# Hybrid attention and state-space layer: the causal mask inside the row maximum, y products ahead of the fourth score block

**Profiler page.** One profiled execution on the slowest core, in us unless ns is written; L12 is line 12 of the kernel. 1 busy time (PEld: TensorE's weight loads), 2 busy tenths in 40 slices (PEclk: granted clock), 3 DMA queues, 4 the chain that ended last, 5 costly groups with the idle time before them and its releaser, 6 DMA issues.

```text
span 511.1 us, 12864 instructions
## 1 busy us (share of the span) xinstructions
PE 495.5 (97%) x5014; PEld 442.1 (87%) x5014; DVE 352.4 (69%) x768; ACT 292.8 (57%) x612; POOL 79.5 (16%) x100
## 2 busy tenths in 40 slices
PE   8999999999999999999999999999999999999993
PEld 7999999899999999999999865766666699999992
DVE  4843659695557675554532598699998899997643
ACT  6643412216347276553634986688986879664531
POOL 1321000000001010000000133234454302100620
PEclk9999999999999999999999999999999999999998
DMA  8642123239799999989987243663534577889712
GB/s 258 250 162 87 64 62 102 91 101 328 259 326 265 329 297 294 311 295 317 298 273 253 38 109 90 216 148 111 149 83 165 212 262 242 269 269 377 258 56 83
DMA packets 58222, 104.25 MB, mean 204 GB/s; under 512 B 7481, under 2 KB 27490, under 8 KB 58034
## 3 DMA queue, kind: packets, MB, share of 16 engines
q1 hardware_dynamic: 58162, 103.43, 61.9%
HBM read 95.75 MB, written 7.76 MB: 203 GB/s over the span
## 4 chain that ended last, share of the span: by engine, by line
PE 78%; DVE 10%; ACT 6%; issue 3%; SPq 2%; DMA 1%; ACTq 0%; DVEq 0%
PE pm L1727 17%; PE pm L1728 16%; PE pm L1729 16%; PE px L1825 3%; PE px L2025 3%; PE pm L2012 3%; PE px L1850 3%; PE pm L2044 3%; DVE w_lo L1036 2%; DVE u L1128 1%; PE px L1988 1%; PE pm L1991 1%; DMA w_raw<-in_w_in 1%; PE pm L2036 1%; PE px L2027 1%
## 5 line engine op out<-in xcount | busy, mean ns | idle before, releaser
L1727 PE MATMUL pm<-xw_hi,w_lo 128*128 128x260 f32 x544 | 158.3, 291 | 1.1 <-DVE w_lo L1207 0.9
L1728 PE MATMUL pm<-xw_lo,w_hi 128*128 128x260 f32 x544 | 153.8, 283 | 0.0
L1729 PE MATMUL pm<-xw_hi,w_hi 128*128 128x260 f32 x544 | 153.7, 282 | 0.0
L606 ACT ACTIVATE w_hi<-w_raw 128x1024 fp32r<-128x1024 f32 (+1 forms) x70 | 72.5, 1038 | 81.6 <-PE pm L1729 68.6
L1036 DVE TENSOR_TENSOR w_lo<-w_raw,w_hi 128x1024 fp32r<-128x1024 f32 (+1 forms) x70 | 85.8, 1233 | 36.7 <-ACT w_hi L606 36.7
L1727 PEld LDWEIGHTS pm<-xw_hi,w_lo 128*128 128x128 f32 x544 | 102.5, 188 | 3.6 <-issue 1.5
L1728 PEld LDWEIGHTS pm<-xw_lo,w_hi 128*128 128x128 f32 x544 | 102.4, 188 | 0.2
L1729 PEld LDWEIGHTS pm<-xw_hi,w_hi 128*128 128x128 f32 x544 | 102.4, 188 | 0.0
L1727 PE MATMUL pm<-mix_hi,w_lo 128*128 128x260 f32 x224 | 63.8, 285 | 0.1
L1729 PE MATMUL pm<-mix_hi,w_hi 128*128 128x260 f32 x224 | 63.4, 283 | 0.0
L1727 PEld LDWEIGHTS pm<-mix_hi,w_lo 128*128 128x128 f32 x224 | 42.2, 188 | 0.6 <-DVE mixlo_a L1440 0.3
(11 more groups left out here) (305 smaller groups left out, 1064.7 us busy)
## 6 DMA issues: line engine op xcount, KB each, us to landing
page<-in_cache SPq DMA_DIRECT2D x128, 288.0 KB, 4.1
w_raw<-in_w_in SPq DMA_DIRECT2D x32, 512.0 KB, 5.1
w_raw<-in_w_out SPq DMA_DIRECT2D x32, 512.0 KB, 5.3
dec<-ac_dram SPq DMA_DIRECT2D x16, 256.0 KB, 9.7
hring<-in_ssm_state SPq DMA_DIRECT2D x8, 512.0 KB, 8.1
o_ssms<-hring SPq DMA_DIRECT2D x8, 512.0 KB, 6.6
w_raw<-in_w_qb SPq DMA_DIRECT2D x6, 384.0 KB, 2.9
xraw<-in_xT SPq DMA_DIRECT2D x8, 260.0 KB, 5.1
```

Source lines behind the costliest of these rows:

```text
L606: act.activation(w_hi[s][:, 0:n], w_raw[s][:, 0:n], ACT.Copy).then_inc(a_whi, 1)
L1727: pe.matmul(out, wl, xh, start=start, stop=False)
L1728: pe.matmul(out, wh, xl, start=False, stop=False)
L1729: return pe.matmul(out, wh, xh, start=False, stop=stop)
```

**Starting point.**

- median of 3 runs: 513.21 us (512.89 to 513.52)
- profiled execution: 512.92 us, span 511.1 us
- TensorE busy: 495.5 us (97%)
- VectorE busy: 352.4 us (69%)
- ScalarE busy: 292.8 us (57%)
- GpSimd busy: 79.5 us (16%)
- mean granted TensorE clock: 0.995

**Reference program.**

```python
sc = (jnp.einsum('bqhr,bkr->bhqk', q_lat, ckv)
      + jnp.einsum('bqhe,bke->bhqk', q_rope, k_rope)).astype(jnp.float32) * SOFTMAX_SCALE
sc = jnp.where(k_pos[None, None, None, :] <= q_pos[None, None, :, None], sc, NEG_BIG)
p = jax.nn.softmax(sc, axis=-1).astype(ckv.dtype)
o = jnp.einsum('bhqk,bkr->bqhr', p, ckv)
...
decay_in = jnp.exp(_segsum(a))
cb = jnp.einsum('bclgn,bcsgn->bcgls', cc, bc)
y_diag = jnp.einsum('bcgls,bgjcls,bcsgjp->bclgjp', cb, decay_in, xdt)
y_off = jnp.einsum('bclgn,bcgjpn,bgjcl->bclgjp', cc, states[:, :-1], jnp.exp(a_cum))
y = y_diag + y_off
```

**Modification.** The mask product leaves TensorE. VectorE's row maximum becomes one instruction that adds a mask (a new tile `causal`, zeros with the mask in its last 128 columns, set by GpSimd at the end of the page work), multiplies by -1, writes the result back to the scores' PSUM bank and takes its minimum; the exponential reads it with scale -1. In a step that has y products, TensorE makes those of `PAIRS[h][0]` ahead of the next head's fourth score block. ScalarE's `decays(5)` goes from ahead of step 0 into step 0 behind the fourth exponential, and `state_decay(0)` follows it; VectorE's `head(5)` goes behind the first y pair of step 0. In step 6 `group_scale(1)` goes behind `gated(6)`. The tile `orow` goes to another address.

```diff
--- before.py
+++ after.py
@@ -224,13 +224,14 @@
             CM_ = o
         if name == "qlp":
             dxs = at("dxs", [P, 2, 8, NB], F, o)
-            orow = at("orow", [P, 2 * P], F, o + 2048)
+            causal = at("causal", [P, NT], F, o + 512)
         if name == "ckbc":
             yt = at("yt", [P, NT], F, o)
             prod = at("prod", [P, 4, NS], F, o)
         if name == "olT":
             gacc = at("gacc", [P, NT], F, o)
         if name == "qr":
+            orow = at("orow", [P, 2 * P], F, o)
             ys = at("ys", [P, 8, NB], F, o)
             gs = at("gs", [P, 8, NB], F, o + 256)
             gq = at("gq", [P, 8, NB], F, o + 512)
@@ -251,9 +252,6 @@
     ckbc, olT, xlast, dtt, acum, toend, ealast = (small[k] for k in ("ckbc", "olT", "xlast", "dtt", "acum", "toend", "ealast"))
     nmh, alpha, rs, epsc, nmx, rsum = (small[k] for k in ("nmh", "alpha", "rs", "epsc", "nmx", "rsum"))
 
-    ident_r = at("ident_r", [P, P], R, CM_ + 4 * P * M_MQ)
-    mask_r = at("mask_r", [P, P], R, CM_ + 4 * P * M_ML)
-
     def col(c):
         return cols[:, c:c + 1]
 
@@ -283,7 +281,7 @@
     s_acb = [sem(f"acb_loaded{s}") for s in range(6)]
     s_hst = sem("state_stored")
     s_hs0 = sem("early_states_stored")
-    a_mask, a_gf, a_out = sem("mask_rounded"), sem("group_factor_done"), sem("out_copied")
+    g_mask, a_gf, a_out = sem("mask_set"), sem("group_factor_done"), sem("out_copied")
     v_cb, a_fall = sem("cb_masked"), sem("decay_exponents_done")
     s_ukl = [sem(f"w_uk_loaded{s}") for s in range(2)]
     s_kv = [sem(f"w_uv_loaded{s}") for s in range(2)]
@@ -815,11 +813,6 @@
                 stack_high(1)
             if i == 22:
                 stack_high(6)
-            if i == 11:
-                act.wait_ge(s_const, 32)
-                act.activation(mask_r, cm[:, M_MQ, :], ACT.Copy).then_inc(a_mask, 1)
-                act.wait_ge(a_mask, 1)
-                act.activation(ident_r, cm[:, M_ID, :], ACT.Copy).then_inc(a_mask, 1)
             if i == 12:
                 act.wait_ge(v_dt, 4)
                 act.activation(dtw[:, 3, 0:64], dtw[:, 1, 0:64], ACT.Exp).then_inc(a_dt, 1)
@@ -876,7 +869,7 @@
             if h >= 2:
                 act.wait_ge(p_ring, RING_AT["t", h - 2, 3] + 1)
             i0, n, k = poff(b), P * (b + 1), 4 * (h % 2) + b
-            act.activation(pr[:, h % 2, i0:i0 + n], px[:, n_ % 3, 0:n], ACT.Exp, bias=nmx[:, k:k + 1], accum_out=rsum[:, k:k + 1])\
+            act.activation(pr[:, h % 2, i0:i0 + n], px[:, n_ % 3, 0:n], ACT.Exp, bias=nmx[:, k:k + 1], scale=-1.0, accum_out=rsum[:, k:k + 1])\
                .then_inc(a_p, 1)
 
         def copy_pt(h, b):
@@ -932,7 +925,6 @@
             exps(0, b)
         act.wait_ge(v_zs, 1)
         act.activation(mix_hi[:, 0:H, NT:TT], zs, ACT.Copy).then_inc(a_zh, 1)
-        decays(5)
         act.wait_ge(a_dx, 1)
 
         for s in range(H - 1):
@@ -947,9 +939,10 @@
                 gated_square(SQUARES[s][0])
             if s in FALLS:
                 decays(FALLS[s][0][0])
+            exps(s + 1, 3)
             if s == 0:
+                decays(5)
                 state_decay(0)
-            exps(s + 1, 3)
             if 3 <= s < 6:
                 gated_square(SQUARES[s][0])
             if s + 2 < H:
@@ -1417,10 +1410,12 @@
 
         def mask_max(h, b):
             n = 4 * h + b
-            x = px[:, n % 3, :]
+            x, w = px[:, n % 3, 0:P * (b + 1)], P * (b + 1)
+            if n == 0:
+                dve.wait_ge(g_mask, 2)
             dve.wait_ge(p_s, n + 1)
-            dve.tensor_reduce(nmx[:, 4 * (h % 2) + b:4 * (h % 2) + b + 1], x[:, 0:P * (b + 1)], AX.X, ALU.max,
-                              negate=True).then_inc(v_m, 1)
+            dve.tensor_tensor_reduce(x, x, causal[:, NT - w:NT], -1.0, -NEG, ALU.add, ALU.min,
+                                     nmx[:, 4 * (h % 2) + b:4 * (h % 2) + b + 1]).then_inc(v_m, 1)
 
         def inverse_sum(h, b):
             dve.wait_ge(a_p, 4 * h + b + 1)
@@ -1519,22 +1514,24 @@
             else:
                 dve.wait_ge(a_zh, 1)
                 dve.tensor_tensor(mixlo_a[:, 0:H, NT:TT], zs, mix_hi[:, 0:H, NT:TT].bitcast(F), ALU.subtract)
-                head(5)
             if s < 6:
                 inverse_sum(s + 1, 2)
             if s in PAIRS:
                 y_pair(PAIRS[s][0])
+            if s == 0:
+                head(5)
             for h in MASKS[1].get(s, ()):
                 head(h)
             inverse_sum(s + 1, 3)
             if s == 6:
                 group_scale(0)
-                group_scale(1)
             if s == 0:
                 state_update(s)
             if s < 6:
                 dots(s)
             gated(s)
+            if s == 6:
+                group_scale(1)
             if s == 1:
                 y_pair(PAIRS[s][1])
 
@@ -1639,6 +1636,9 @@
             pool.wait_ge(v_ev, UNIT0[XI[t]] + 2)
             pool.tensor_copy(xlast[:, t, :], xbc[:, t, NT - 3:TT]).then_inc(g_last, 1)
 
+        pool.wait_ge(p_sc, NSTEP)
+        pool.memset(causal[:, 0:NT - P], 0.0).then_inc(g_mask, 1)
+        pool.tensor_copy(causal[:, NT - P:NT], cm[:, M_MQ, :]).then_inc(g_mask, 1)
         for n in range(2 * NCH):
 
             c, g = n // 2, n % 2
@@ -2016,14 +2016,12 @@
             pe.wait_ge(a_ring, RING_AT["k", h] + 1)
             pe.wait_ge(v_qsl, STACK_AT[h])
             if h == 0:
-                pe.wait_ge(a_mask, 2)
                 pe.wait_ge(v_krl, 1)
             for b in blocks:
                 n, w = 4 * h + b, P * (b + 1)
                 if n >= 3:
                     pe.wait_ge(a_p, n - 2)
                 pe.matmul(px[:, n % 3, 0:w], q[:, h, P * b:P * b + P], kn[:, h % 2, 0:w], start=True, stop=False)
-                pe.matmul(px[:, n % 3, P * b:w], ident_r, mask_r, start=False, stop=False)
                 pe.matmul(px[:, n % 3, 0:w], qs[h][:, P * b:P * b + P], kr_lo[:, 0:w], start=False, stop=False)
                 pe.matmul(px[:, n % 3, 0:w], qs[h][:, P * b:P * b + P], kr_hi[:, 0:w], start=False, stop=True)\
                   .then_inc(p_s, 1)
@@ -2098,10 +2096,10 @@
                 scores(h + 1, range(3))
             probs_t(h, 0)
             probs_t(h, 1)
+            if h in PAIRS:
+                y_pair(PAIRS[h][0])
             if h + 1 < H:
                 scores(h + 1, (3,))
-            if h in PAIRS:
-                y_pair(PAIRS[h][0])
             if h + 2 < H:
                 keys(h + 2)
             outs(h, 0)
```

**After the run.** The kernel now needs 0.56% more time.

The changed kernel takes 516.30 us, median of six executions (513.96 to 517.52), against 513.05 us before (512.40 to 513.75): a ratio of 1.0056, 95% interval 1.0042 to 1.0069. It is slower by some 3 us. The six executions differ with the mean granted TensorE clock: 513.96 us at 0.996, 515.29 at 0.993, 516.57 at 0.991, 516.02 and 516.60 at 0.990, 517.52 at 0.988. The profiled one is the first of them, with a span of 512.2 us against 511.1. So its trace shows the waits, but not all of the loss.

What follows compares the result with a forecast made beforehand. TensorE was taken as the nearest limit, with VectorE's loop setting the pace in steps 2 to 5; -3.8 + 1.9 + 0.6 = -1.3 us gave 511.9 us, range 509.5 to 514.2.

Steps and rivals of the forecast that it cites:

- -3.8 (mask products gone): TensorE's queue in the attention steps: 32 identity products removed at 0.12 us each, 3.8 us, all on the path while TensorE limits.
- +1.9 (that part of it lost where VectorE sets the pace): Steps 2 to 5: the TensorE queue saving there, 4 x 0.48 = 1.9 us, is lost because VectorE's loop sets the pace.
- +0.6 (longer steps there): Steps 2 to 5: each step grows by 0.15 us on top of the lost saving, 0.6 us in all.
- Each maximum costs 0.13 us more: VectorE's 32 maxima: accumulator read 0.08 us plus PSUM write 0.05 us each, 4.2 us in all, about 0.5 us per step.
- In steps 2 to 5 VectorE sets the pace and a step grows by 0.15 us: VectorE's fourth maximum comes later and y products wait for a decay multiply behind two maxima; VectorE's loop limits, 0.15 us a step.
- The sixth decay is worth little: Moving the sixth decay out of ScalarE's way gains little, since ScalarE has as much work as before; no size given.
- The stated way to the other side: Steps 2 to 5: VectorE idles about 1.2 us before each fourth maximum, handing all to TensorE; about 514.5 us.
- 509.4: The forecast time in us if TensorE stays the limit in all steps.

**Why the prediction was wrong.**

The prediction was 511.9 us, faster, by the sum -3.8 (mask products gone) +1.9 (that part of it lost where VectorE sets the pace) +0.6 (longer steps there). Measured was 516.30 us against 513.05, slower, and outside the range of 509.5 to 514.2. Of the 4.4 us between 511.9 and 516.30 the saving explains 1.0: 3.8 - 1.9 = 1.9 us were booked, and 0.9 came when the y products stayed in their old place (512.28 us). The other 3.4 us are the new order of the y products, booked at 0.6 us and measured at 4.0. This term failed most.

**The main cause is the order of the y products.** With only the y products put behind the fourth score block again, the kernel takes 512.28 us; with the y products ahead and nothing else changed, 516.51 us. So the order costs 4.0 us in one setting and 3.3 in the other, and mask and decay together are a gain of 0.9. Its cost has two parts. One is the granted clock, 1.2 to 1.9 us. Filling TensorE's waits with products that nobody reads brought the changed kernel from 516.30 to 515.15 us, 1.15 us less with more work. The upper bound is what is left of the 4.0 us when the other part is taken off. That part is the longer steps themselves: two traces at full clock, with the y products ahead and behind, differ by 2.1 us in span (512.2 against 510.1), as five steps are 3.4 us longer together and 1.3 us are won elsewhere.

**"TensorE's queue shrinks by 3.8 us, all on the path": the size in the queue was fair, the path was not.** The first three score blocks start-to-start became 0.33 us shorter in a step. But TensorE then waits for the first exponential to free the bank, and 0.23 us go there: a step went from 10.95 to 10.80 us. The mask move alone gave 1.4 us (511.79). The limit behind TensorE was ScalarE's queue, of which the sum had no term. With the mask alone moved, VectorE had begun the second maximum at 372.78, but ScalarE, without a gap since 370.85 with a decay and a state decay, began the first exponential at 373.86, and TensorE went on at 374.44. The profile of before had the same sequence: the first two maxima start at 372.88, the exponential only at 374.15, right behind the state decay. TensorE's 97% were no proof that it had no second limit right behind it.

**"Each maximum costs 0.13 us more": wrong, it is 0.01 to 0.04.** It takes 697 ns against 687 over 512 columns and 456 against 418 over 256, and the accumulator read overlaps the next instruction. From the first maximum to the decay multiply VectorE took 0.58 us after (374.61 to 375.19) and 0.63 before (372.88 to 373.51). Of the 4.2 us that the prediction charged to VectorE about 0.5 are there (32 x 0.01 to 0.04). In their place the sum needed the idle time.

**"In steps 2 to 5 VectorE sets the pace and a step grows by 0.15 us": the mechanism was right, the size and the place were off.** The steady steps, from step 3 on, went from 10.95 us to 11.37, by 0.43. VectorE is idle for 1.51 us ahead of the fourth maximum, and the y products wait 0.81 us for the decay multiply of the same step. The loop is closed: fourth scores, VectorE's remaining work of the step, first maxima, decay multiply, y products, fourth scores. Moving the decay multiply ahead of the two maxima shortened it only to 11.26 us: 0.58 us of maxima left the chain, but the multiply then ran beside a GpSimd addition and took 1.16 us instead of 0.68. One step grew by more than these. Where two decay multiplies are due at once, TensorE waits 1.84 us and the step is 14.30 instead of 13.27. GpSimd holds these multiplies up:

```profile
350.30 1.69 POOL L1675 TENSOR_TENSOR gacc<-sq,sq 128x512 f32<-128x512 f32 x1 [2.04 <-ACT sq L621]
...
351.37 1.76 DVE L1360 TENSOR_TENSOR dec<-dec,cbt 128x512 f32<-128x512 f32 x2
```

Two take 1.76 us, and 1.28 with the y products ahead alone, where GpSimd's addition met another VectorE instruction. The Trainium skill's page "SBUF — State Buffer", section "Who interferes with whom", says that a VectorE instruction with two SBUF inputs contends with a GpSimd instruction that reads SBUF. The trace agrees: the multiplies and the addition read SBUF, the addition ends at 351.99, and the pair is done 1.14 us later, at 353.13. But the hold-up is not new. In the kernel before the pair took even longer:

```profile
350.81 1.29 POOL L1675 TENSOR_TENSOR gacc<-sq,sq 128x512 f32<-128x512 f32 x1 [2.98 <-ACT sq L623]
351.40 1.85 DVE L1367 TENSOR_TENSOR dec<-dec,cbt 128x512 f32<-128x512 f32 x2
```

There it cost TensorE nothing, as the fourth score block stood ahead of the y products, which began at 353.99. The new order puts the pair on TensorE's path.

**"The sixth decay is worth little": about right in the time, but it makes a long wait with the new order.** With the y products behind, moving the decay (and with it the group scaling) changed 511.79 to 512.28 us. With them ahead, ScalarE gets the fourth maximum of step 0 late, and then has the decay and a state decay in front of the key copy that TensorE needs:

```profile
330.59 0.69 ACT L872 ACTIVATE pr<-px,nmx 128x512 f32<-128x512 f32 x1 [1.40 <-DVE nmx L1417]
331.27 1.27 ACT L838 ACTIVATE dec<-dec,acum 128x128 f32<-128x128 f32 x4
332.57 0.63 ACT L841 ACTIVATE dec<-dec 128x512 f32<-128x512 f32 x1
333.11 1.26 ACT L848 ACTIVATE hring<-hring,dxs 128x128 f32<-128x128 f32 x4
334.27 0.57 ACT L863 ACTIVATE kn<-pm 128x512 f32<-128x512 f32 x1
334.90 0.33 PE L2034 MATMUL pm<-cm,pr 128*128 128x128 f32 x1 [1.70 <-ACT kn L863]
```

TensorE waits 1.70 us, and step 0-1 takes 12.41 us against 10.95. In the stretch before it 1.52 us had been won (13.43 against 14.95), so the early steps come out even. With the y products ahead and the decay in its old place TensorE has no such wait, and the two stretches together take 25.3 us against 25.8. No run moved the decay alone with the new order.

**The granted clock was not in the sum at all.** A wait was charged its own length. With the y products ahead alone, the granted clock was 0.50 from 354 to 356 us and 0.66 in the next 2 us, right behind a wait of 2.10 us: TensorE ran at 1.2 instead of 2.4 GHz, and the stretch was 1.6 us longer than with the wait filled. The Trainium skill's page "TensorE: Matmul & The Clock Gate", section "What's actually happening", says that the chip sets the clock between these two levels by how busy TensorE has recently been. The runs agree: with waits of 1.70 to 2.10 us the executions stood at 0.988 to 0.996, with the waits filled all eight stood at 0.993 to 0.996.

The stated way to the other side, VectorE idle the full 1.2 us ahead of each fourth maximum at 514.5 us in all, named the right cause, but its price was in part luck. Its 4 x 1.2 us on top of 509.4 make 514.2, the idle time was 1.51 us and lengthened a step by only 0.43, and the step with two multiplies was not in it. The one execution of the changed kernel at a clock of 0.996 took 513.96 us. Of the 2.3 us by which the median lies above that, 1.2 to 1.9 are the clock.

Which of its waits the clock fell behind in the other five executions of the changed kernel, and whether VectorE and GpSimd also met there in a worse way, is open, as none of them has a trace.

**What to carry to other kernels.**

When a product is moved ahead of another in a full queue, follow the one that moves back: here the fourth scores came 1.8 us later to a VectorE that had 1 us to spare in a step, and it handed part of the idle time on. A queue that is 97% busy can gain little from less work if the engine it waits for arrives just in time: here ScalarE, whose first exponential stood behind a decay and a state decay. Look at what stands ahead of that instruction before booking the saving. Waits of 1.7 to 2.1 us in a TensorE that is otherwise full are to be priced with the clock that may fall behind them, 1.6 to 1.7 us each in the three traces that show it. An experiment that moves an instruction is to be read with the new length of that instruction. And when the times of a kernel scatter, put them beside the granted clock of each execution first.

**What the runs showed of the hardware that was not expected.**

- An addition of a mask, a scaling, a write back to PSUM and a minimum in one VectorE instruction costs little more than the plain row maximum: 697 against 687 ns over 512 columns, 456 against 418 over 256, 289 against 281 over 128.
- One TensorE wait of about 2 us was enough for a stretch at half clock, in a stream that was otherwise full: 2.10 us in the trace with the y products ahead alone, 1.88 us with the decay multiply moved, and 1.70 us in one trace but not in another with the same wait. Behind 1.84 us in the trace of the changed kernel it did not fall, nor behind 1.43 us where step 2 alone had the new order.
- Added TensorE work made a kernel faster: 1.15 us less with about 3.4 us of products that nobody reads.
- Which of GpSimd and VectorE began first decided who was held up: VectorE's addition took 1.60 us instead of 0.56 when GpSimd's began 0.08 us ahead, and GpSimd's took 1.69 us instead of 1.27 when both began together.
